# Self attention's queries in split precision: one product for both halves of the activations

## The chip, the cores and the metric

One Trainium2 chip, the same program on 8 of its cores, each with its own tokens. The metric is the device time of the slowest core in microseconds (us). A core's engines are TensorE (PE in the profile, its weight loads PEld), VectorE (DVE), ScalarE (ACT), GpSimd (POOL) and SyncE (SP, here the queue of most DMAs). They run their own instruction streams and meet in semaphores.

## The reference, cut to what matters

One layer of a decoder trunk. Ahead of the change stands half a SwiGLU, behind it windowed self attention and a convolution branch:

```python
yp = ffn_half_step(yp, ffn1_norm[l], ffn1_gate[l], ffn1_up[l], ffn1_down[l])
q, k, v, u = project_in(rmsnorm(yp, mix_norm[l]), w_in[l])   # h @ w_in, split in q | k | v | a | g
o_a = merge_by_denominator([dilated_branch_prompt(q, k, v, slopes, wdw, dil)
                            for (wdw, dil) in DILATED_BRANCHES])
```

`q` has 512 channels, and a core needs them for its 8 sample tokens and its 176 own prompt tokens. `a` and `g` make the convolution's input `u = a * sigmoid(g)`. All is fp32 to the caller.

## The kernel before, in words

**Split products.** A fp32 product is made from two halves of each operand: a weight unit `raw` (128 x 1024) becomes `wh` (high, rounded to fp32r, by ScalarE's `hi_part`) and `wl = raw - wh` (low, by a `lo_part` on GpSimd, L2189, or on VectorE, L1729). The activations become `hh` and `hl` in the same way (`norm_lo`, L1704). `three` (L695 to L697) then adds high x high, low weights x high activations, and high weights x low activations into one bank of PSUM. Channels lie on the partitions, tokens along the columns. K is 1024, that is KT = 8 tiles of 128, so a unit of 128 output channels takes 24 matmuls.

**The stage.** After the last `down` products of the first feed-forward step, TensorE makes the query units q0 to q3 (`("q", j)`, L849 ff.), 256 columns each, in banks 2, 3, 6 and 7. Then come the sum of squares of the second half of the tokens (`norm_sums(NI, 1)`, L709 and L711), the gated units a0 and g0 (392 columns, 24 matmuls each, from L695), and `turned_roots` (L736), ten tiny matmuls which read `rs`, the inverse norms. They wait for the semaphore "rstd" of both token halves, thus for the second inversion on VectorE. After them come a1, g1, a2 and so on, with transposes between.

**VectorE's order**, written out by hand in one stream: the last eight sums of the down products (L1780) with `norm_lo` between, `lo_part` of q2 and q3 (LATE_QUERIES, L1729), the inversion of the first token half (`norm_inverse(NI, 0)`, a reciprocal at L1692), `lo_part` of a0 (FIRST_GATED), then `queries(j)` for j = 0 to 3, which multiplies PSUM by `rs_all` into `qs` (L1914, 8 columns) and twice into `Qd` (L1918, 64 rows x 180), then `norm_inverse(NI, 1)`, and then the gate's products (L1974 ff.), which need g0.

**GpSimd's order**: its low parts go in the order of the units, leaving out q2, q3, a0 and the v units. Before g0 it waits until `lo_done` counts all units before g0, a0's on VectorE among them. Then g0, a1, g1, a2, g2 follow, each as soon as ScalarE's high part is there. A high part needs the raw unit (its DMA waits for the low part of the unit four loads before, which had the buffer) and the place of the unit four before (a2 takes a0's, once TensorE is done with a0). ScalarE's high part of g2 is queued behind the sigmoid of g0 and behind the copy of the turned roots.

`hf` ([P, 4, 300]) is a buffer of the feed-forward step which has no reader any more at the queries.

Of the kernel before, what the change touches and what calls it, by code (L numbers as in the profile page):

```python
# [25 lines left out]
F32R = mybir.dt.float32r  # L26
ALU = mybir.AluOpType
# [4 lines left out]
P = 128  # L32
D = 1024
KT = D // P
SEQ, NB, TS = 1024, 8, 8
# [18 lines left out]
T1 = TA + FAR  # L54
QROWS = NOWN // 2
QB = 60
QBLOCKS = -(-NOWN // QB)
# [14 lines left out]
KEYB = 10  # L72
OLDKEYS = KEYB * P
NKEY = OLDKEYS + TS
QCOLS = 256
NSTEP = CT * QBLOCKS

SLOTS = 4
# [98 lines left out]
Q_BANKS = (2, 3, 6, 7)  # L177
# [23 lines left out]
FIRST_GATED = SPLIT.index(("a", 0))  # L201
# [24 lines left out]
def decoder_layer(nc, I, O):  # L226
# [3 lines left out]
    def S(name):  # L230

        if name not in made:
            made[name] = ctx.enter_context(nc.semaphore(name))
        return made[name]
# [40 lines left out]

    R1 = keep.end
    one = Region(R1)
    hh = one("hh", [P, KT, T1], F32R)
    hl = one("hl", [P, KT, T1], F32R)
    hidh = one("hidh", [P, 4, NC, CHUNK], F32R)  # L280
    hidl = one("hidl", [P, 4, NC, CHUNK], F32R)
    R3 = one.end
# [1 line left out]
    hf = one("hf", [P, 4, CHUNK])  # L284
# [6 lines left out]
    qs = one("qs", [P, CT, TS])  # L291
    Qd = one("Qd", [P, CT, QBLOCKS, 2, QB])
# [80 lines left out]
    ps = ctx.enter_context(nc.psum_tensor("ps", [P, 8, 512], F32))  # L373

    def strip(i):
        return slice(STRIP * i, STRIP * (i + 1))
# [14 lines left out]
    def place(u):  # L391

        if u in FIRST_FFN:
            i = 2 * FIRST_FFN.index(u)
            return first_ffn[:, i], first_ffn[:, i + 1]
        slot = (OWN_UNITS + OWN_RING.index(u) if u in OWN_RING else u) % SLOTS
        return wh[:, slot], wl[:, slot]
# [39 lines left out]
    def source(u):  # L437

        n, j = SPLIT[u]
        if "_sums" in n:  # L440
            i = 2 * (j - PLAIN) + n.startswith("up")
            late = n.endswith("34")
            return wsum[:, int(late)], (S("wsum"), 4 * i + (4 if late else 3)), slice(0, KT)
        n, _, which = n.partition("_")
        m = LOAD_AT[n, 2 * j + (which == "second") if which else j]
        ks = slice(KT // 2 if which == "second" else 0, KT)
        return raw_place(m)[:, ks], raw_arrived(m), ks
# [20 lines left out]
    def conv_order():  # L468

        ops, made, last = [], [0] * CT, None  # L470
        for tiles, n in TAPS_GATED + ((CT, NCONV - sum(n for _, n in TAPS_GATED)),):
            for _ in range(n):
                left = [c for c in range(tiles) if made[c] < CONVW]
                c = min([c for c in left if c != last] or left, key=lambda c: made[c])
                ops.append((c, made[c]))
                made[c] += 1
                last = c
        return ops
# [24 lines left out]
    def head_rows(h):  # L503
        return slice(HD * (h % 2), HD * (h % 2) + HD)
# [37 lines left out]
    rs_all = rs[:, 0:NC].rearrange("p c n -> p (c n)")  # L542
# [148 lines left out]
    def _(pe):  # L691
        pe.wait_ge(S("consts"), 4)

        def three(out, w_hi, w_lo, a_hi, a_lo, first, last, more=False):
            pe.matmul(out, w_hi, a_hi, start=first, stop=False, skip_group_check=more)  # L695
            pe.matmul(out, w_lo, a_hi, start=False, stop=False, skip_group_check=more)  # L696
            return pe.matmul(out, w_hi, a_lo, start=False, stop=last, skip_group_check=more)  # L697

        def unit(n, j):

            u = SPLIT_AT[n, j]
            pe.wait_ge(lo_done, u + 1)
            return place(u)

        def norm_sums(N, c):

            out = ps[:, N.bank + c, 0:N.chunks[c][1]]
            pe.wait_ge(*N.after("added", (c + 1) * (KT - 2)))
            pe.matmul(out, ones[:], N.rs(c), start=True, stop=False)  # L709
            pe.wait_ge(*N.after("sq", (c + 1) * KT))  # L710
            pe.matmul(out, ones[:], N.square(c, KT - 1), start=False, stop=True).then_inc(N.sem("summed"), 1)  # L711
# [5 lines left out]
        for w in range(KT):  # L717
            hi, lo = unit("ck", w)
            if w >= 4:
                pe.wait_ge(S("mk_out"), w - 3)  # L720
            for k in range(KT):
                if w == 0:
                    pe.wait_ge(*NM.after("lo", k + 1))
                mm = three(ps[:, w % 4, 0:NMEM], hi[:, k], lo[:, k], mh[:, k], ml[:, k], k == 0, k == KT - 1)
# [16 lines left out]
        for k in range(KT):  # L741
            hi, lo = (w.rearrange("p k n -> p (k n)") for w in unit("cv", k))
            for m in range(MT):
                for half in range(2):
                    cols = slice(512 * half, 512 * half + 512)
                    if (k, m, half) == (0, MT - 1, 1):

                        pe.wait_ge(*N1.after("std", NC))
                    mm = three(ps[:, 4 + 2 * m + half, :], mh[:, k, m * P:(m + 1) * P], ml[:, k, m * P:(m + 1) * P],
                               hi[:, cols], lo[:, cols], k == 0, k == KT - 1)  # L750
# [92 lines left out]
        for j in range(CT):  # L843
            hi, lo = unit("q", j)
            if j == 0:
                norm_sums(NI, 0)
            if j == 2:
                pe.wait_ge(S("down_added"), NC * KT * (NF // 2))
            for k in range(KT):  # L849
                if j == 0:  # L850
                    pe.wait_ge(*NI.after("lo", k + 1))
                mm = three(ps[:, Q_BANKS[j], 0:QCOLS], hi[:, k], lo[:, k], hh[:, k, 0:QCOLS], hl[:, k, 0:QCOLS],
                           k == 0, k == KT - 1)
            mm.then_inc(S("q_done"), 1)
        norm_there(NI, 1)
        norm_sums(NI, 1)
# [70 lines left out]
        def value_products(hi, lo, j, kk, t):  # L927
            k = 2 * j + kk
            whi, wlo = (w[:, 4 * kk:4 * kk + 4].rearrange("p a n -> p (a n)") for w in (hi, lo))
            rows = slice(t * VROWS, (t + 1) * VROWS)  # L930
            if k == 0 and t == VT - 1:
                pe.wait_ge(S("k_scaled"), NC * CT)
            return three(ps[0:VROWS, t, :], hh[:, k, rows], hl[:, k, rows], whi, wlo, k == 0, k == KT - 1)
# [10 lines left out]
        for j in range(CT - 1):  # L944
            hi, lo = unit("v", j)
            for kk in range(2):
                for t in range(VT):
                    mm = value_products(hi, lo, j, kk, t)
            mm.then_inc(S("v_done"), 1)
        hi, lo = unit("v", CT - 1)  # L950
        for t in range(VT):
# [4 lines left out]
            for kk in range(2):  # L956
                mm = value_products(hi, lo, CT - 1, kk, t)
# [51 lines left out]
        for t in range(KEYB):  # L1009
            mm = pe.transpose(ps[:, t // 4, t % 4 * P:(t % 4 + 1) * P], Ss[:, t * P:(t + 1) * P], ident[:])  # L1010
            if t % 4 == 3:
                mm.then_inc(S("spt_done"), 1)
        mm = pe.transpose(ps[0:TS, 2, 2 * P:3 * P], Ss[:, OLDKEYS:NKEY], ident[:])
# [3 lines left out]
        for t in range(KEYB):  # L1017
            if t % 4 == 0:
                pe.wait_ge(S("spt_out"), t // 4 + 1)
            for c in range(CT):  # L1020
                pe.matmul(ps[strip(c), 6, 0:P], PTs[:, t, strip(c)], Vc[:, t, c * P:(c + 1) * P], start=(t == 0),
                          stop=False)
        pe.wait_ge(S("spt_out"), 4)
        for c in range(CT):
            mm = pe.matmul(ps[strip(c), 6, 0:P], PTs[0:TS, KEYB, strip(c)], vtok[0:TS, 0, c * P:(c + 1) * P],
                           start=False, stop=True)
# [82 lines left out]
        for c in range(CT):  # L1109
            mm = pe.matmul(ps[:, 3, 0:T2], ones[:], ysq[:, c], start=(c == 0), stop=(c == CT - 1))  # L1110
# [544 lines left out]
    def _(dve):  # L1655
# [34 lines left out]
        def norm_inverse(N, c):  # L1690
            dve.wait_ge(*N.after("std", c + 1))
            dve.reciprocal(N.rs(c), N.rs(c)).then_inc(N.sem("rstd"), 1)  # L1692
            dve.wait_ge(*N.after("rstd", c + 1))

        def norm_lo(N, c, k):

            i = c * KT + k
            dve.wait_ge(*N.after("hi", i + 1))
            hi = N.place(N.hi, c, k).bitcast(F32)
            if N is N1:  # L1700
                dve.tensor_tensor(N.place(N.lo, c, k), hf[:, i % 4, 0:N.chunks[c][1]], hi, ALU.subtract  # L1701
                                  ).then_inc(N.sem("lo"), 1)
            else:
                dve.scalar_tensor_tensor(out=N.place(N.lo, c, k), in0=N.place(N.src, c, k), scalar=N.gain_of(k),  # L1704
                                         in1=hi, op0=ALU.mult, op1=ALU.subtract).then_inc(N.sem("lo"), 1)
# [19 lines left out]
        def lo_part(u):  # L1725
            dve.wait_ge(hi_done, u + 1)
            src, _, ks = source(u)
            hi, lo = place(u)
            dve.tensor_tensor(lo[:, ks], src, hi[:, ks].bitcast(F32), ALU.subtract).then_inc(lo_done, 1)  # L1729
# [23 lines left out]
        for i in range(8):  # L1753
            c, k = divmod(2 * i, KT)
# [131 lines left out]
        for g in range(PLAIN, NF // 2):  # L1886
            for w in range(2):
                i = 2 * (g - PLAIN) + w
# [21 lines left out]
        def queries(j):  # L1910
            dve.wait_ge(S("q_done"), j + 1)

            bank = Q_BANKS[j]
            dve.tensor_tensor(qs[:, j], ps[:, bank, 0:TS], rs_all[:, 0:TS], ALU.mult).then_inc(S("q_out"), 1)  # L1914
            blocks = slice(TS, TS + QBLOCKS * QB)
            for i in range(2):
                rows = head_rows(i)
                dve.tensor_tensor(Qd[rows, j, :, i], ps[rows, bank, blocks].rearrange("p (b n) -> p b n", b=QBLOCKS),  # L1918
                                  rs_all[rows, blocks].rearrange("p (b n) -> p b n", b=QBLOCKS), ALU.mult
                                  ).then_inc(S("q_out"), 1)  # L1920

        dve.wait_ge(lo_done, LATE_QUERIES[0])
        for k in range(3, KT):
            norm_lo(NI, 1, k)
            if k in (3, 5):
                lo_part(LATE_QUERIES[k // 2 - 1])
        norm_inverse(NI, 0)
        lo_part(FIRST_GATED)
        dve.wait_ge(S("mem_stored"), 16)
        dve.wait_ge(S("query_blocks"), 1)  # L1930
        for j in range(CT):
            queries(j)
# [32 lines left out]
        for j in range(CT):  # L1965
# [4 lines left out]
            bank = 4 + 2 * (j % 2)  # L1970
# [394 lines left out]
```

## Time and profile before

| | us |
|---|---|
| median of 3 runs (lowest, highest) | 876.62 (876.62, 877.36) |
| the profiled execution's own time | 876.58 |
| its span on the slowest core, from the first instruction to the last | 874.8 |
| spans of the 8 cores | 872.9 to 874.8 |

| engine | busy us | share of the span |
|---|---|---|
| PE | 850.8 | 97% |
| PEld | 825.2 | 94% |
| DVE | 543.4 | 62% |
| ACT | 391.0 | 45% |
| POOL | 447.5 | 51% |

In the timelines a row has start, duration, engine, line, operation, output and inputs, shapes and count; brackets hold the engine's idle time just before and what ended it. Rows of one form that follow each other are merged (x2 and so on). Matmuls overlap, so a matmul's duration (0.28 us) is longer than the distance from one start to the next (0.12 us); the distance is what a matmul costs.

### The profile page before, as it was taken

Reading aid. Unit: us, or ns where it says so; the run is one execution under the profiler, and the core shown is the slowest. Engines: PE = TensorE matmul, PEld = TensorE weight load, DVE = VectorE, ACT = ScalarE, POOL = GpSimd, SP = SyncE. Lnnn points to the kernel's source line nnn. Section 1 sums busy time; section 2 is a strip of 40 time slices with the busy share of each in tenths; the row PEclk is TensorE's granted clock in tenths of the full one; section 3 lists DMA queues with packets and bytes.
Section 4 is the critical chain, followed back from the end, with each engine's and each line's share of the span. In section 5 each row is a group of like instructions: output and inputs, shape, how many; then the busy total and the mean of one; then the engine's idle time right before and its main releaser. Section 6 shows DMA issues by size and latency. Waiting matters only on the chain.

```text
span 874.8 us, 15119 instructions; the slowest of 8 cores (872.9 to 874.8 us)
## 1 busy us (share of the span) xinstructions
PE 850.8 (97%) x5906; PEld 825.2 (94%) x5906; DVE 543.4 (62%) x964; ACT 391.0 (45%) x715; POOL 447.5 (51%) x250
## 2 busy tenths in 40 slices
PE   4999999999999999999999999999999999999996
PEld 4989999999999999999999999978898899999996
DVE  4898773846647475474748668997434474345445
ACT  5756425344353443534437432116654564444442
POOL 0615627676686766867677643100004227666771
PEclk9999999999999999999999999999999999999999
DMA  8677203131331313314134523468768255665650
GB/s 255 221 221 192 74 25 119 55 117 49 97 105 63 123 49 98 97 51 142 50 121 154 186 97 110 146 183 237 231 210 272 97 193 191 234 226 218 217 216 36
DMA packets 36514, 126.31 MB, mean 144 GB/s; under 512 B 5089, under 2 KB 7649, under 8 KB 35329
## 3 DMA queue, kind: packets, MB, share of 16 engines
q1 hardware_dynamic: 35076, 118.65, 41.7%
q10 hardware_dynamic: 1239, 5.42, 2.4%
q0 software_dynamic: 128, 1.28, 0.4%
q8 instruction: 47, 0.77, 0.4%
q14 instruction: 24, 0.20, 0.1%
HBM read 119.16 MB, written 6.17 MB: 143 GB/s over the span
## 4 chain that ended last, share of the span: by engine, by line
PE 86%; DVE 8%; issue 2%; DMA 2%; ACT 1%; SPq 0%; DVEq 0%; ACTq 0%
PE ps L695 19%; PE ps L697 18%; PE ps L696 18%; PE ps L1061 9%; PE ps L1233 6%; PE ps L1063 4%; PE ps L1100 2%; DVE wl L1729 2%; PE ps L974 2%; DVE x L1780 2%; PE ps L940 1%; DMA early_raw<-in_split 1%; DVE hf L1713 1%; PE ps L1088 1%; DVE hl L1701 1%
## 5 line engine op out<-in xcount | busy, mean ns | idle before, releaser
L2189 POOL TENSOR_TENSOR wl<-raw,wh 128x1024 fp32r<-128x1024 f32 (+1 forms) x119 | 269.5, 2279 | 156.6 <-ACT wh L1269 129.8
L1269 ACT CAST wh<-raw 128x1024 fp32r<-128x1024 f32 (+1 forms) x148 | 146.7, 995 | 110.9 <-PE ps L697 76.6
L695 PE MATMUL ps<-hh,wh 128*128 128x300 f32 (+2 forms) x504 | 154.2, 306 | 0.8 <-DVE hl L1701 0.5
L697 PE MATMUL ps<-hl,wh 128*128 128x300 f32 (+2 forms) x504 | 153.9, 305 | 0.0
L696 PE MATMUL ps<-hh,wl 128*128 128x300 f32 (+2 forms) x504 | 153.8, 305 | 0.0
L2189 POOL TENSOR_TENSOR wl<-wsum,wh 128x1024 fp32r<-128x1024 f32 x36 | 88.7, 2474 | 70.7 <-ACT wh L1269 70.7
L695 PE MATMUL ps<-hidh,wh 128*128 128x300 f32 x352 | 106.6, 303 | 0.5
L697 PE MATMUL ps<-hidl,wh 128*128 128x300 f32 x352 | 105.7, 300 | 0.0
L696 PE MATMUL ps<-hidh,wl 128*128 128x300 f32 x352 | 105.3, 299 | 0.0
L1061 PE MATMUL ps<-h,wh 128*128 128x368 f32 x336 | 98.5, 362 | 0.0
L695 PEld LDWEIGHTS ps<-hh,wh 128*128 128x128 f32 x504 | 95.2, 189 | 1.5 <-DVE wl L1729 0.7
L696 PEld LDWEIGHTS ps<-hh,wl 128*128 128x128 f32 x504 | 94.9, 188 | 0.1
L697 PEld LDWEIGHTS ps<-hl,wh 128*128 128x128 f32 x504 | 94.9, 188 | 0.0
L697 PE MATMUL ps<-hsuml,wh 128*128 128x300 f32 x288 | 86.5, 300 | 0.0
L695 PE MATMUL ps<-hsumh,wh 128*128 128x300 f32 x288 | 86.4, 300 | 0.0
L696 PE MATMUL ps<-hsumh,wl 128*128 128x300 f32 x288 | 86.4, 300 | 0.0
L1780 DVE SCALAR_TENSOR_TENSOR x<-ps,x 128x300 f32<-128x300 f32 x176 | 77.0, 459 | 10.1 <-PE ps L697 9.7
L1063 PE MATMUL ps<-h,wl 128*128 128x184 f32 x294 | 72.5, 247 | 0.0
L1269 ACT CAST wh<-wsum 128x1024 fp32r<-128x1024 f32 x36 | 37.9, 1053 | 77.1 <-DVE wsum L1849 55.9
L2189 POOL TENSOR_TENSOR wl<-early_raw,wh 128x1024 fp32r<-128x1024 f32 x4 | 9.5, 2385 | 115.8 <-ACT wh L1269 115.8
L695 PEld LDWEIGHTS ps<-hidh,wh 128*128 128x128 f32 x352 | 66.1, 188 | 2.5 <-DVE x L1780 2.5
L696 PEld LDWEIGHTS ps<-hidh,wl 128*128 128x128 f32 x352 | 66.5, 189 | 0.0
(268 smaller groups left out, 1839.0 us busy)
## 6 DMA issues: line engine op xcount, KB each, us to landing
raw<-in_split SPq DMA_DIRECT2D x148, 512.0 KB, 4.7
wd<-in_direct SPq DMA_DIRECT2D x22, 512.0 KB, 5.0
whole<-in_whole SPq DMA_DIRECT2D x16, 512.0 KB, 7.7
Kc<-in_cache_k SPq DMA_DIRECT2D x4, 640.0 KB, 5.6
Vc<-in_cache_v SPq DMA_DIRECT2D x5, 512.0 KB, 7.2
x<-in_xT SPq DMA_DIRECT2D x4, 600.0 KB, 11.2
pb<-in_prompt_bias SPq DMA_DIRECT2D x8, 281.2 KB, 6.7
early_raw<-in_split SPq DMA_DIRECT2D x4, 512.0 KB, 8.8
```

The source lines that it names most:

```text
L695: pe.matmul(out, w_hi, a_hi, start=first, stop=False, skip_group_check=more)
L696: pe.matmul(out, w_lo, a_hi, start=False, stop=False, skip_group_check=more)
L697: return pe.matmul(out, w_hi, a_lo, start=False, stop=last, skip_group_check=more)
L974: mm = pe.matmul(ps[:, 6 + n % 2, 0:QP], vtok[:, t, c * P:(c + 1) * P], PT[:, n % 2, t], start=(t == 0), stop=(t == VT - 1))
L1061: mm = pe.matmul(out, hi[:, k], src[:, k], start=(k == 0), stop=(k == KT - 1))
L1063: pe.matmul(out[:, 0], lo[:, k], src[:, k, 0], start=False, stop=False)
L1100: mm = pe.matmul(ps[:, out_bank(w), 0:T2], tile[:, k], mixT[:, k], start=(k == 0), stop=(k == KT - 1))
L1233: mm = pe.matmul(ps[:, 4 + d // 2, d % 2 * T2:(d % 2 + 1) * T2], wt[:, d], hid2[:, f % 4], start=(f == 0 and d % 2 == 0), stop=(f == NF - ...
L1269: act.copy(place(u)[0][:, ks], src).then_inc(hi_done, 1)
L1729: dve.tensor_tensor(lo[:, ks], src, hi[:, ks].bitcast(F32), ALU.subtract).then_inc(lo_done, 1)
L1780: dve.scalar_tensor_tensor(out=x[:, d, c0:c0 + cn], in0=ps[:, 4 + j % 4, 0:cn], scalar=0.5, in1=x[:, d, c0:c0 + cn], op0=ALU.mult, op1=ALU.add
L2189: pool.tensor_tensor(lo[:, ks], src, hi[:, ks].bitcast(F32), ALU.subtract).then_inc(lo_done, 1)
```

## The change

`QCOLS` falls from 256 to 188 (8 + 3 x 60), the columns which are read afterwards. `hh` and `hl` become the two halves of one tensor, `hboth`, at the same addresses. For each k the queries take two matmuls in place of three: the high weights meet both halves of the activations in one matmul of 2 x 188 columns (the two halves side by side in the bank), and the low weights meet the high half in one of 188 columns, added to the first 188 columns of the bank. At the last k the two stand in the other order. VectorE then copies the second 188 columns out of PSUM into `hf`, adds the first 188 to them there, each step behind a semaphore, and makes `qs` and `Qd` by the same three multiplications as before, which now read `hf` in place of PSUM. The `lo_part` of a0 moves from behind the inversion of the first token half to ahead of it. Nothing else changes; the sum is the same in another order of addition.

```diff
-QCOLS = 256
+QCOLS = TS + QBLOCKS * QB
...
-    hh = one("hh", [P, KT, T1], F32R)
-    hl = one("hl", [P, KT, T1], F32R)
+    hboth = one("hboth", [P, 2, KT, T1], F32R)
+    hh, hl = hboth[:, 0], hboth[:, 1]
...
             for k in range(KT):
                 if j == 0:
                     pe.wait_ge(*NI.after("lo", k + 1))
-                mm = three(ps[:, Q_BANKS[j], 0:QCOLS], hi[:, k], lo[:, k], hh[:, k, 0:QCOLS], hl[:, k, 0:QCOLS],
-                           k == 0, k == KT - 1)
+                both = ps[:, Q_BANKS[j], 0:2 * QCOLS].rearrange("p (a n) -> p a n", a=2)
+                if k == KT - 1:
+                    pe.matmul(both[:, 0], lo[:, k], hh[:, k, 0:QCOLS], start=False, stop=False)
+                mm = pe.matmul(both, hi[:, k], hboth[:, :, k, 0:QCOLS], start=(k == 0), stop=(k == KT - 1))
+                if k < KT - 1:
+                    pe.matmul(both[:, 0], lo[:, k], hh[:, k, 0:QCOLS], start=False, stop=False)
             mm.then_inc(S("q_done"), 1)
...
             dve.wait_ge(S("q_done"), j + 1)
 
-            bank = Q_BANKS[j]
-            dve.tensor_tensor(qs[:, j], ps[:, bank, 0:TS], rs_all[:, 0:TS], ALU.mult).then_inc(S("q_out"), 1)
+            q = hf[:, j, 0:QCOLS]
+            dve.tensor_copy(q, ps[:, Q_BANKS[j], QCOLS:2 * QCOLS]).then_inc(S("q_added"), 1)
+            dve.wait_ge(S("q_added"), 2 * j + 1)
+            dve.tensor_tensor(q, ps[:, Q_BANKS[j], 0:QCOLS], q, ALU.add).then_inc(S("q_added"), 1)
+            dve.wait_ge(S("q_added"), 2 * j + 2)
+            dve.tensor_tensor(qs[:, j], q[:, 0:TS], rs_all[:, 0:TS], ALU.mult).then_inc(S("q_out"), 1)
             blocks = slice(TS, TS + QBLOCKS * QB)
             for i in range(2):
                 rows = head_rows(i)
-                dve.tensor_tensor(Qd[rows, j, :, i], ps[rows, bank, blocks].rearrange("p (b n) -> p b n", b=QBLOCKS),
+                dve.tensor_tensor(Qd[rows, j, :, i], q[rows, blocks].rearrange("p (b n) -> p b n", b=QBLOCKS),
                                   rs_all[rows, blocks].rearrange("p (b n) -> p b n", b=QBLOCKS), ALU.mult
                                   ).then_inc(S("q_out"), 1)
...
             if k in (3, 5):
                 lo_part(LATE_QUERIES[k // 2 - 1])
+        lo_part(FIRST_GATED)
         norm_inverse(NI, 0)
-        lo_part(FIRST_GATED)
         dve.wait_ge(S("mem_stored"), 16)
```

## Rows read from the trace of the kernel before

**Rows 1.** The page: busy time by engine, and the chain by engine.

```profile
PE 850.8 (97%) x5906; PEld 825.2 (94%) x5906; DVE 543.4 (62%) x964; ACT 391.0 (45%) x715; POOL 447.5 (51%) x250
PE 86%; DVE 8%; issue 2%; DMA 2%; ACT 1%; SPq 0%; DVEq 0%; ACTq 0%
```

**Rows 2.** Stretch behind the change: length, busy PE, PEld, DVE, ACT, POOL, clock, DMA.

```profile
500.00:560.00 60.00, 60.00 (x377) 59.83 (x376) 46.83 (x82) 14.44 (x20) 22.59 (x16) 1.00 0.37 116
```

**Rows 3.** Timeline of PE: from q2 to the turned roots.

```profile
482.12 0.39 PE L695 MATMUL ps<-hh,wh 128*128 128x256 f32 x1 [0.32 <-DVE wl L1729]
482.34 0.28 PE L696 MATMUL ps<-hh,wl 128*128 128x256 f32 x1
...
487.91 0.67 PE L709 MATMUL ps<-rs,ones 128*128 128x300 f32 x2
...
488.80 0.46 PE L695 MATMUL ps<-hh,wh 128*128 128x392 f32 x1
489.10 0.34 PE L696 MATMUL ps<-hh,wl 128*128 128x392 f32 x1
...
497.48 1.11 PE L736 MATMUL ps<-ident,rs 128*120 128x1 f32 x10
```

**Rows 4.** Timeline of PE: last pair of two later units in the paired form.

```profile
700.37 0.28 PE L1060 MATMUL ps<-co,wl 128*128 128x184 f32 x1
...
702.61 0.28 PE L1060 MATMUL ps<-co,wl 128*128 128x184 f32 x1
```

**Rows 5.** Timeline of DVE over the stage.

```profile
483.45 1.21 DVE L1729 TENSOR_TENSOR wl<-raw,wh 128x1024 fp32r<-128x1024 f32 x1
...
485.47 2.02 DVE L1692 RECIPROCAL rs<-rs 128x300 f32<-128x300 f32 x1
487.52 1.23 DVE L1729 TENSOR_TENSOR wl<-raw,wh 128x1024 fp32r<-128x1024 f32 x1
488.66 0.16 DVE L1914 TENSOR_TENSOR qs<-ps,rs 128x8 f32<-128x8 f32 x1
...
489.48 0.17 DVE L1914 TENSOR_TENSOR qs<-ps,rs 128x8 f32<-128x8 f32 x1
...
491.93 2.03 DVE L1692 RECIPROCAL rs<-rs 128x300 f32<-128x300 f32 x1
497.78 0.57 DVE L1974 TENSOR_TENSOR sga<-ps,rs 128x392 f32<-128x392 f32 x1 [3.82 <-PE ps L697]
```

**Rows 6.** Groups of DVE by form (busy us, mean ns of one, idle before).

```profile
L1674 DVE TENSOR_TENSOR hid<-ps,hid 128x184 f32<-128x184 f32 x22 | 7.7, 350 | 19.8 <-ACT hid L1633 19.8
...
L1942 DVE COPY U<-ps 128x408 f32<-128x408 f32 x4 | 2.3, 582 | 3.3 <-PE ps L892 3.3
```

**Rows 7.** Timeline of POOL over the stage: low parts of g0, a1, g1, a2; g2.

```profile
488.83 9.46 POOL L2189 TENSOR_TENSOR wl<-raw,wh 128x1024 fp32r<-128x1024 f32 x4 [6.07 <-DVE wl L1729]
499.99 2.39 POOL L2189 TENSOR_TENSOR wl<-raw,wh 128x1024 fp32r<-128x1024 f32 x1 [1.70 <-ACT wh L1269]
```

**Rows 8.** Timeline of ACT: high parts of g1 and of a2.

```profile
488.39 1.05 ACT L1269 CAST wh<-raw 128x1024 fp32r<-128x1024 f32 x1 [1.61 <-DMA raw<-in_split]
...
493.45 1.05 ACT L1269 CAST wh<-raw 128x1024 fp32r<-128x1024 f32 x1 [3.60 <-PE ps L697]
```

**Rows 9.** Timeline of POOL, short windows in the feed-forward step: two neighbours.

```profile
355.12 1.30 POOL L2189 TENSOR_TENSOR wl<-raw,wh 128x512 fp32r<-128x512 f32 x1
...
356.38 2.85 POOL L2189 TENSOR_TENSOR wl<-raw,wh 128x1024 fp32r<-128x1024 f32 x1
```

**Rows 10.** Timeline of DVE, the same stretch: two neighbours with both inputs in SBUF.

```profile
355.67 1.30 DVE L1844 TENSOR_TENSOR wsum<-raw 128x512 f32<-128x512 f32 x1 [0.23 <-issue]
356.89 2.88 DVE L1846 TENSOR_TENSOR wsum<-raw 128x512 f32<-128x512 f32 x1
359.70 0.68 DVE L1849 TENSOR_TENSOR wsum<-wsum,raw 128x512 f32<-128x512 f32 x1
```

**Rows 11.** Timeline of PE: the first product, and the longest idle time after it.

```profile
12.75 0.55 PE L695 MATMUL ps<-mh,wh 128*128 128x256 f32 x1 [12.75 <-DVE wl L1729]
...
17.79 0.28 PE L697 MATMUL ps<-ml,wh 128*128 128x256 f32 x1
...
671.29 0.37 PE L1170 MATMUL ps<-ident,Xb 88*128 88x88 f32 x2 [0.95 <-DVE Xb L2104]
```

## The prediction, made before the changed kernel ran

> **What bounds the kernel now.** I read the page first: TensorE is busy 97% of the span, and the chain which ended last is 86% TensorE and 8% VectorE [rows 1]. So a microsecond counts if it is on TensorE, or where TensorE waits for VectorE. The table by stretch says which of the two holds behind the change: from 500 to 560 us TensorE is busy all 60 us, VectorE 47 [rows 2]. What delays TensorE ahead of that stretch reaches the end in full, since nothing there has spare time to take it back. Then I read the four engines' timelines side by side from 475 to 500 us. On TensorE two places matter. Query unit q2 starts at 482.12 after a wait of 0.32 us for its low part from VectorE, and the turned roots start at 497.48, at once behind g0 [rows 3]. On VectorE the second inversion begins at 491.93 and takes 2.03, so the roots are there at 493.96, 3.5 us before TensorE asks; then VectorE idles 3.82 us [rows 5]. That slack is what the change spends. On GpSimd four low parts of 2.36 us each (9.46 / 4) run without a gap from 488.83 on, over the whole time in which VectorE makes the queries [rows 5, 7].
>
> **TensorE's part.** Now a query matmul of 256 columns costs (487.91 - 482.34) / 47 = 0.1185 us, one of 392 columns (497.48 - 489.10) / 47 = 0.178 [rows 3], thus 0.00044 us a column. A query unit is 24 x 0.1185 = 2.84 us. The new form has its like in the output projection of cross attention, where the two halves also lie apart: 2.24 us for a unit of 8 pairs of 368 and 184 columns [rows 4]. With 12 columns more a pair, 8 x 12 x 0.00044 = 0.04: 2.28 us. That is 0.56 us less a unit, 2.25 us for the four. Bounds: not under 32 x 564 x 0.00044 = 7.9 us for all four, not over the 11.4 of now.
>
> Most of it is not gained. q2 waits for VectorE already, and VectorE's work up to there depends on nothing that the queries do, so q2 stays at 482.12: the 1.13 us of q0 and q1 become wait. A start behind a wait costs 0.22 where 0.12 is usual (482.12 to 482.34) [rows 3], so q2 ends at 482.12 + 0.10 + 2.28 = 484.50. The low part of q3 ends at 483.45 + 1.21 = 484.66 [rows 5], and q3 runs from 484.72 to 487.10. Now it ends at 487.91, so 0.81 us is gained. The sums of squares take 0.89 (487.91 to 488.80) [rows 3], and a0 can start at 487.99.
>
> **The moved low part.** a0's low part now ends at 487.52 + 1.23 = 488.75, hard before a0 starts at 488.80 [rows 3, 5]: without the move it would eat the gain. Moved, it runs from 485.47 to 486.70 (its high part was made while q2's wait lasted), and the first inversion ends where the low part does now: VectorE reaches the queries at 488.66 as before. The move costs VectorE nothing, and a0, g0 end at 487.99 + 8.68 = 496.67. But GpSimd's g0 is queued behind this low part and follows it by 0.08 (488.75 to 488.83) [rows 5, 7]: GpSimd starts at 486.78 and takes g0 to 489.14, then a1, then g1 (its high part ends at 489.44), then a2 (its high part comes 0.81 us earlier with TensorE, 492.64 to 493.69) [rows 7, 8]. g2's high part stands behind g0's sigmoid and the roots, so GpSimd has four operations here and then stops.
>
> **VectorE's part.** A query took 489.48 - 488.66 = 0.82 us [rows 5]. It gains a copy and an addition, both behind a semaphore. The nearest rows are 350 ns for 184 columns with PSUM, and 582 for a copy of 408 [rows 6]: 1.03 ns a column, so 355 ns each at 188, and with the semaphore about 0.38 and 0.39. That makes 1.59 us a query, 6.36 for four, and the roots 488.66 + 6.36 + 2.03 = 497.05 instead of 493.96. Against TensorE's 496.67 that alone would cost only 0.4 of the 0.8 gained.
>
> **The multiplications, however, change sides.** They now read both inputs from SBUF. What such an operation does beside GpSimd is seen in the feed-forward step [rows 9, 10]. A GpSimd low part of 512 columns ran from 355.12 to 356.42. VectorE's sum from 355.67 needs 0.68 alone, and took 1.30: it ended 0.55 after GpSimd. GpSimd's next one, from 356.38, took 2.85 instead of 2.36: it waited for that sum. VectorE's next sum, from 356.89, took 2.88, until 359.77, 0.54 behind the end of GpSimd's. So the two exclude each other for whole instructions, and if both have more to do they alternate. The query multiplications of now have one input in PSUM, and run at 0.82 us a query in the middle of four low parts: they don't wait. The Trainium skill says the same ("SBUF — State Buffer", section "Who interferes with whom": a VectorE operation with two SBUF inputs and a GpSimd operation that reads SBUF lock each other out, and the later one is fully blocked); without this rule the sum would be the 0.4 us gain of the paragraph above.
>
> So: copy and addition of query 0 go to 489.43. GpSimd took a1 at 489.14 and holds until 491.50. `qs` (about 0.1) runs then, g1 takes 491.6 to 493.95, the first `Qd` runs to 494.15, a2 takes until 496.5, the second `Qd` ends at 496.75. One query has met three low parts. GpSimd is empty now, queries 1 to 3 take 3 x 1.59 = 4.77 to 501.5, and the second inversion 2.03: roots at 503.55, TensorE at 503.6. That is 6.1 us later than 497.48. If `qs` asks first instead, ahead of g0's end, one place in the alternation shifts and it is 502.95, 5.5 us later. If VectorE kept its turn over all three multiplications, queries 0, 1 and 2 would each wait once, and the roots come at 502.35: 4.9 us. I take 6.1, as the alternation of rows 9 and 10 has it. Nobody else is hurt: SP's loads stand on low parts that come no later, and VectorE's later work has slack.
>
> **The clock.** TensorE then idles from 496.67 to 503.6, 6.9 us, which happens nowhere in this kernel once it has started. Rows show two levels. Behind the idle 12.75 us of the start, the 256-column matmuls stand 0.213 us apart up to 17.8 (1.2 GHz), then 0.1185 (2.4 GHz); the longest later wait, 0.95 us, leaves the clock up [rows 11]. The 23 steps of the start took 5.04 us where 2.73 would do, 0.10 of it the restart: 2.2 us lost. Bounds: 0 and 2.2, perhaps 3 if the low level lasts longer; I take 2.1, as 6.9 us is several times the wait that did nothing. The Trainium skill ("TensorE: Matmul & The Clock Gate", section "Part 1: The HAM clock gate") has idleness bring the low level back, which the runs can show here.
>
> **The sum**, on the profiled execution's 876.58 (its span 874.8, 1.8 around it; the median of the runs is 876.62, the same): + 6.1 + 2.1 = 884.8.
>
> **Rivals.** (1) The lock as above and the clock stays up, or VectorE keeps its turn: + 4.9 to + 6.1, that is 881.5 to 882.7. For it: no row shows a wait between 1 and 12 us. Against: the alternation is plain in rows 9 and 10. (2) Not slower: the multiplications don't wait, because they are small (half the partitions, 180 columns), or because GpSimd's low parts are by chance elsewhere. The place is the second inversion. Up to a query stage of 496.67 - 2.03 - 0.05 - 488.66 = 5.93 us TensorE never waits and the time is 876.58 - 0.8 = 875.8; at the 6.36 worked out it is 876.2. It decides from there: each further microsecond is one of the total. Against it, four low parts fill exactly this time. (3) The change doesn't do what it says on TensorE: the paired matmul costs as much as three. Then a0 starts at 488.8, but the roots are still set by VectorE: 884.8 minus nothing, so this rival can't be told by the time. (4) A real gain would need q2's low part earlier, for all 2.25 us; nothing in the change does that: 874.3.
>
> **How the numbers follow.** A measurement of this kernel tells 0.2%, 1.75 us, from no change. Forecast (lock, alternation, low clock) 0.55, between 883.3 and 887; rival 1 0.27, from 880 to 883.3; rival 2 0.10, which is "same"; rival 4 and other gains 0.03; the rest, slower by less or more than the range, 0.05. Range 880.0 to 887.0. Faster 0.03, same 0.10, slower 0.87.
>
> **What would show it.** The pairs 0.285 us apart and q3's end near 487.1; low parts of g0 to a2 from 486.8 to 496.5; in query 0 three multiplications of 2 us each, and 0.1 to 0.35 in the later ones; TensorE idle some 7 us before L736, put down to the reciprocal; matmuls of 392 columns twice as far apart behind it. I am wrong if the multiplications keep 0.34 us beside GpSimd, or if TensorE's wait is short.

## The result, and the profile after

| | before | changed |
|---|---|---|
| profiled execution, us | 876.58 | 885.28 |
| span of the slowest core | 874.8 | 883.5 |
| median span of the cores, die 0 and die 1 | 873.6, 873.9 | 882.4, 882.3 |
| ratio to before, 95% interval | | 1.0097 [1.0081, 1.0113] |

The changed kernel is slower by 0.97%, some 8.5 us. The median over all its five executions, 904.94, says something else: in three of them two cores ran at a lower clock, and the ratio leaves those out, as does all that follows.

The page of the changed kernel, busy time by engine, TensorE's clock in 40 slices, and the chain:

```profile
PE 852.6 (97%) x5874; PEld 826.5 (94%) x5874; DVE 558.9 (63%) x972; ACT 390.5 (44%) x715; POOL 447.1 (51%) x250
...
PEclk9999999999999999999999899999999999999999
...
PE 83%; DVE 10%; issue 3%; DMA 2%; ACT 1%; SPq 1%; POOL 0%; DVEq 0%; ACTq 0%
```

TensorE has 32 matmuls less than in [rows 1], VectorE is busy 15.5 us more, and one slice in the middle has a lower clock. VectorE's share of the chain rose from 8% to 10%. Who waited for whom on TensorE (us in total, times, longest), the three largest:

```profile
PE ps L695 <- DVE wl L1733: 12.7, 2, 12.5
PE ps L736 <- DVE rs L1696: 5.6, 1, 5.6
...
PE ps L855 <- DVE wl L1733: 1.7, 2, 1.3
```

The first is the start of the kernel, as before. The second is new: the turned roots wait for the second inversion. The timeline of PE around it (it answers to [rows 3]; the profiled core is another, all its times are some 0.15 us later at the start of the queries):

```profile
475.02 0.74 PE L709 MATMUL ps<-rs,ones 128*128 128x300 f32 x2
...
475.88 0.56 PE L855 MATMUL ps<-hboth,wh 128*128 128x376 f32 x1
...
478.07 0.27 PE L854 MATMUL ps<-hboth,wl 128*128 128x188 f32 x1
...
480.32 0.28 PE L854 MATMUL ps<-hboth,wl 128*128 128x188 f32 x1
...
481.25 0.44 PE L855 MATMUL ps<-hboth,wh 128*128 128x376 f32 x1 [0.46 <-DVE wl L1733]
...
485.06 0.44 PE L855 MATMUL ps<-hboth,wh 128*128 128x376 f32 x1 [1.27 <-DVE wl L1733]
...
488.22 0.56 PE L695 MATMUL ps<-hboth,wh 128*128 128x392 f32 x1
...
502.80 2.16 PE L736 MATMUL ps<-ident,rs 128*120 128x1 f32 x10 [5.62 <-DVE rs L1696]
504.82 0.67 PE L695 MATMUL ps<-hboth,wh 128*128 128x392 f32 x1
505.29 0.53 PE L696 MATMUL ps<-hboth,wl 128*128 128x392 f32 x1
505.62 0.53 PE L697 MATMUL ps<-hboth,wh 128*128 128x392 f32 x1
```

The first sums of squares of the kernel before, for the same distance:

```profile
474.87 0.74 PE L709 MATMUL ps<-rs,ones 128*128 128x300 f32 x2 [0.18 <-POOL rs L2197]
```

A query unit takes 480.32 - 478.07 = 2.25 us, so the pairs do what they are meant to. TensorE waits for q2 and q3 instead, and gets from the first sums to a0 in 488.22 - 475.02 = 13.20 us, where it took 488.80 - 474.87 = 13.93. After g0 it stands still for 5.62 us ahead of L736. Behind that, matmuls of 392 columns are 0.33 us apart, not 0.178. The timeline of DVE over the queries (answers to [rows 5]):

```profile
489.00 0.35 DVE L1918 COPY hf<-ps 128x188 f32<-128x188 f32 x1
489.38 0.35 DVE L1920 TENSOR_TENSOR hf<-ps,hf 128x188 f32<-128x188 f32 x1
489.77 2.08 DVE L1922 TENSOR_TENSOR qs<-hf,rs 128x8 f32<-128x8 f32 x1
491.78 2.80 DVE L1926 TENSOR_TENSOR Qd<-hf,rs 64x180 f32<-64x180 f32 x2
494.61 0.35 DVE L1918 COPY hf<-ps 128x188 f32<-128x188 f32 x1
495.00 0.35 DVE L1920 TENSOR_TENSOR hf<-ps,hf 128x188 f32<-128x188 f32 x1
495.39 1.47 DVE L1922 TENSOR_TENSOR qs<-hf,rs 128x8 f32<-128x8 f32 x1
496.79 0.71 DVE L1926 TENSOR_TENSOR Qd<-hf,rs 64x180 f32<-64x180 f32 x2
...
500.71 2.03 DVE L1696 RECIPROCAL rs<-rs 128x300 f32<-128x300 f32 x1
```

and the four low parts on POOL meanwhile (answers to [rows 7]):

```profile
487.10 9.74 POOL L2197 TENSOR_TENSOR wl<-raw,wh 128x1024 fp32r<-128x1024 f32 x4 [3.18 <-DVE wl L1733]
```

An 8-column multiplication takes 2.08 us: it starts to wait at 489.77, in the middle of GpSimd's second low part, and is done at 491.85, when that is. One of the next two waits for the third, the `qs` of query 1 for the fourth, until 496.86; GpSimd is through at 496.84. From there on every multiplication has its normal length. The copies and additions between them, which have one input in PSUM, take 0.35 us beside the same low parts. The last view is the table by stretch (length, busy PE, PEld, DVE, ACT, POOL, clock, DMA):

```profile
487.44:502.80 15.36, 9.74 (x54) 9.17 (x53) 14.76 (x23) 3.80 (x4) 9.40 (x4) 0.90 0.65 178
502.80:509.80 7.00, 7.00 (x25) 7.00 (x26) 1.58 (x3) 1.64 (x3) 2.38 (x1) 0.50 0.06 7
509.80:520.00 10.20, 10.20 (x59) 10.14 (x59) 2.88 (x5) 3.40 (x5) 3.84 (x2) 1.00 0.29 100
```

TensorE's granted clock falls while it waits (0.90 over the first stretch), is at 0.50, the 1.2 GHz level, for 7.0 us after it, and then at 2.4 GHz again.

### The profile page after: what moved, and what is told of

Read it like the earlier page. It is cut to its first block, busy times and chain, and to the rows that moved or that the text cites. A ratio compares the mean times of both kernels' runs of the same rounds, so it can differ in the third digit from the quotient of the medians.

```text
span 883.5 us, 15063 instructions; the slowest of 8 cores (880.5 to 883.5 us)
## 1 busy us (share of the span) xinstructions
PE 852.6 (97%) x5874; PEld 826.5 (94%) x5874; DVE 558.9 (63%) x972; ACT 390.5 (44%) x715; POOL 447.1 (51%) x250
## 4 chain that ended last, share of the span: by engine, by line
PE 83%; DVE 10%; issue 3%; DMA 2%; ACT 1%; SPq 1%; POOL 0%; DVEq 0%; ACTq 0%
PE ps L695 17%; PE ps L697 17%; PE ps L696 17%; PE ps L1065 9%; PE ps L1237 6%; PE ps L1067 3%; PE ps L1104 2%; DVE wl L1733 2%; PE ps L1092 2%; DMA raw<-in_split 2%; DVE x L1784 2%; PE ps L978 2%; PE ps L944 1%; DVE hboth L1708 1%; DVE rs L1696 1%
## 5 line engine op out<-in xcount | busy, mean ns | idle before, releaser
L695 PE MATMUL ps<-hboth,wh 128*128 128x300 f32 (+1 forms) x472 | 146.0, 309 | 0.5 <-DVE hboth L1705 0.5
L697 PE MATMUL ps<-hboth,wh 128*128 128x300 f32 (+1 forms) x472 | 145.8, 309 | 0.0
L696 PE MATMUL ps<-hboth,wl 128*128 128x300 f32 (+1 forms) x472 | 145.7, 309 | 0.0
L695 PEld LDWEIGHTS ps<-hboth,wh 128*128 128x128 f32 x472 | 90.0, 191 | 0.8 <-issue 0.7
L696 PEld LDWEIGHTS ps<-hboth,wl 128*128 128x128 f32 x472 | 89.6, 190 | 0.1
L697 PEld LDWEIGHTS ps<-hboth,wh 128*128 128x128 f32 x472 | 89.6, 190 | 0.0
```

## The experiments

Two distances on TensorE serve as measure, each the mean of the 8 cores in the profiled execution, from the first row of a line in the timeline to the first of the other: A, from the first sum of squares (L709) to the turned roots (L736), which holds the queries, a0, g0 and the wait; and B, from the roots to the first transposes of a0's channels, that is over the ten small matmuls of the roots and the 24 of a1, which shows the clock.

| kernel | A, us | B, us | ratio to before, 95% interval |
|---|---|---|---|
| before | 22.6 (22.3 to 22.9) | 5.35 | 1 |
| changed | 27.6 (27.3 to 27.9) | 8.45 (7.9 to 8.8) | 1.0097 [1.0081, 1.0113] |
| queries_only | 29.4 | 8.2 (7.8 to 8.6) | 1.0115 [1.0095, 1.0135] |
| move_only | 22.4 | 5.35 | 0.9995 [0.9984, 1.0005] |
| sum_in_psum | 22.2 | 5.45 | 0.9998 [0.9988, 1.0008] |
| pe_kept_busy | 27.6 | 5.44 | 1.0059 [1.0042, 1.0075] |
| three_188 | 22.5 | 5.35 | 1.0007 [0.9997, 1.0017] |
| low_first_only | 22.6 | 5.35 | 1.0000 [0.9990, 1.0009] |
| three_188_first | 21.4 | 5.35 | 0.9985 [0.9975, 0.9994] |
| pairs_copied_by_act | 20.8 | 5.44 | 0.9986 [0.9976, 0.9996] |

**The sum in PSUM (sum_in_psum).** The test of the main cause: the same instructions in the same order, only the operands lie elsewhere.

```diff
-            dve.tensor_tensor(q, ps[:, Q_BANKS[j], 0:QCOLS], q, ALU.add).then_inc(S("q_added"), 1)
+            both = ps[:, Q_BANKS[j], 0:QCOLS]
+            dve.tensor_tensor(both, both, q, ALU.add).then_inc(S("q_added"), 1)
...
-            dve.tensor_tensor(qs[:, j], q[:, 0:TS], rs_all[:, 0:TS], ALU.mult).then_inc(S("q_out"), 1)
+            dve.tensor_tensor(qs[:, j], both[:, 0:TS], rs_all[:, 0:TS], ALU.mult).then_inc(S("q_out"), 1)
...
-                dve.tensor_tensor(Qd[rows, j, :, i], q[rows, blocks].rearrange("p (b n) -> p b n", b=QBLOCKS),
+                dve.tensor_tensor(Qd[rows, j, :, i], both[rows, blocks].rearrange("p (b n) -> p b n", b=QBLOCKS),
```

> The changed kernel, but the addition writes its sum back into PSUM and the three multiplications of a query read it there, so each VectorE operation has one input in SBUF at most; counts, sizes and semaphores are the same. Theory of the lock: a query takes 1.6 us at any time, the roots come near 497.2, TensorE waits under 0.6 us and its clock stays up: 876.3, that is 9 us less than the changed kernel. Rival, the length of VectorE's work and its semaphores: 885, as the changed kernel.

Its profiled execution took 876.19. DVE's timeline over the first query, and POOL's:

```profile
489.50 0.35 DVE L1918 COPY hf<-ps 128x188 f32<-128x188 f32 x1
489.89 0.36 DVE L1921 TENSOR_TENSOR ps<-ps,hf 128x188 f32<-128x188 f32 x1
490.28 0.17 DVE L1923 TENSOR_TENSOR qs<-ps,rs 128x8 f32<-128x8 f32 x1
490.37 0.71 DVE L1927 TENSOR_TENSOR Qd<-ps,rs 64x180 f32<-64x180 f32 x2
491.10 0.35 DVE L1918 COPY hf<-ps 128x188 f32<-128x188 f32 x1
...
495.92 2.03 DVE L1696 RECIPROCAL rs<-rs 128x300 f32<-128x300 f32 x1
```

```profile
487.61 9.46 POOL L2198 TENSOR_TENSOR wl<-raw,wh 128x1024 fp32r<-128x1024 f32 x4 [3.18 <-DVE wl L1733]
```

GpSimd works all the time, and nothing waits: 1.60 us a query, four in 6.42 (489.50 to 495.92), where the changed kernel took 11.71 (489.00 to 500.71). The lock (the two engines excluding each other for whole instructions) is 5.3 us of VectorE's time, and without it the whole loss of 8.5 us is gone. The copy, the addition and their semaphores leave TensorE waiting 0.3 us for the roots, on every core; the forecast without the lock had 0.4.

**The two halves of the change, each by itself (queries_only, move_only).** Both undo or do the swap of two lines:

```diff
-        lo_part(FIRST_GATED)
         norm_inverse(NI, 0)
+        lo_part(FIRST_GATED)
```

for queries_only against the changed kernel, and the reverse of it against the kernel before for move_only.

> The changed kernel with the low part of a0 put back behind the first inversion. Theory of the lock (a VectorE operation with both inputs in SBUF and a GpSimd low part exclude each other): GpSimd's four low parts move back to 488.8 to 498.3, so the multiplications meet all four of them instead of three and the roots come about 1 us later than in the changed kernel: 886 to 887. Rival, the added copy and addition alone are what delays: GpSimd doesn't matter, the second inversion ends about 497.1 and the time is 876.6.

> The kernel before with only the low part of a0 moved ahead of the first inversion. Theory of the lock: the query multiplications read PSUM and wait for nobody, though GpSimd starts 2 us earlier; TensorE is where it was, 876.5. Rival, it is GpSimd's earlier start that hurts VectorE whatever the operands are: 880 or more.

Without the move the kernel took 887.03 in its profiled execution, 1.75 more, and A is 1.8 us longer. As expected the multiplications met four low parts in place of three, but the fourth cost 1.8 us and not 1 (DVE's timeline; in each of the first four rows one operation waited):

```profile
490.47 1.82 DVE L1922 TENSOR_TENSOR qs<-hf,rs 128x8 f32<-128x8 f32 x1
492.21 2.79 DVE L1926 TENSOR_TENSOR Qd<-hf,rs 64x180 f32<-64x180 f32 x2
...
495.81 1.48 DVE L1922 TENSOR_TENSOR qs<-hf,rs 128x8 f32<-128x8 f32 x1
497.22 2.77 DVE L1926 TENSOR_TENSOR Qd<-hf,rs 64x180 f32<-64x180 f32 x2
...
500.79 0.17 DVE L1922 TENSOR_TENSOR qs<-hf,rs 128x8 f32<-128x8 f32 x1
500.87 0.70 DVE L1926 TENSOR_TENSOR Qd<-hf,rs 64x180 f32<-64x180 f32 x2
```

The stage took VectorE 489.70 to 503.21, 13.5 us; and a0 waited 0.55 us for its low part, which I had foreseen as "without the move it would eat the gain". The move by itself changes nothing that can be measured, with GpSimd 2 us earlier. So in these runs GpSimd's place mattered to the multiplications when both their inputs lay in SBUF, and not when one lay in PSUM.

**TensorE kept busy (pe_kept_busy).** The changed kernel, with the wait filled:

```diff
         gated(0, 1)
+        pe.wait_ge(*NI.after("std", NC))
+        for _ in range(28):
+            pe.matmul(ps[:, 1, 0:TA], place(0)[0][:, 0], hh[:, 0, 0:TA], start=True, stop=True)
         pe.wait_ge(*NI.after("rstd", NC))
```

> The changed kernel, with 28 matmuls of 392 columns whose results nobody reads (28 x 0.178 = 5.0 us) ahead of TensorE's wait for the roots. Theory of the clock (the low level behind the wait costs 3.3 of the 8.7 us): the clock stays up, the roots come at the same time, 882.0. Rival, the 3.3 us behind the wait are a backlog of the other engines: 885.3 as the changed kernel.

881.51 in the profiled execution. The timeline of PE, and the table by stretch:

```profile
496.47 5.08 PE L915 MATMUL ps<-hboth,wh 128*128 128x392 f32 x28
502.25 1.21 PE L736 MATMUL ps<-ident,rs 128*120 128x1 f32 x10 [0.71 <-DVE rs L1699]
503.32 0.43 PE L695 MATMUL ps<-hboth,wh 128*128 128x392 f32 x1
503.59 0.34 PE L696 MATMUL ps<-hboth,wl 128*128 128x392 f32 x1
```

```profile
486.88:502.25 15.37, 14.67 (x81) 14.09 (x80) 14.78 (x23) 4.45 (x5) 9.41 (x4) 1.00 0.62 190
502.25:507.70 5.45, 5.45 (x34) 5.40 (x35) 1.59 (x3) 1.65 (x3) 2.39 (x1) 1.00 0.00 0
```

A is that of the changed kernel, so the roots come no earlier. But the clock stays at 1.00, B falls from 8.45 to 5.44, and the ratio from 1.0097 to 1.0059. The clock's share is 3 to 4 us of the loss: the difference of the two profiled executions is 3.8, that of B 3.0, that of the ratios 3.3. The loss that is left, 0.59% or 5.2 us, is what A grew by (5.0).

**What TensorE's part is worth (three_188, low_first_only).** Each is one edit of the kernel before:

```diff
-QCOLS = 256
+QCOLS = TS + QBLOCKS * QB
```

```diff
+        for u in LATE_QUERIES:
+            lo_part(u)
         for k in range(3, KT):
             norm_lo(NI, 1, k)
-            if k in (3, 5):
-                lo_part(LATE_QUERIES[k // 2 - 1])
```

> The kernel before with 188 columns in place of 256 and still three products, no halves to add and no move. If a matmul of 188 columns costs its columns (188 x 0.00044 us and some overhead, about 0.09 us), a query unit takes 24 x 0.09 = 2.2 us, as little as the pairs do, and VectorE gets no work. The time stays 876.6 all the same, as a0 waits for its low part (488.75). If three short matmuls are dearer than the pairs, the distance between them is near 0.12 us as at 256 columns.

> The kernel before with the low parts of q2 and q3 ahead of the last five low parts of the activations on VectorE. TensorE loses its wait for q2 (0 to 0.3 us), then waits for a0's low part, which stays where it is: 876.5. Rival: VectorE's order here matters by itself, over 1 us either way.

Neither moves the time, as each leaves a0 waiting for its own low part. The distance between matmuls missed my figure. PE's timeline of three_188:

```profile
476.59 0.27 PE L695 MATMUL ps<-hh,wh 128*128 128x188 f32 x1
476.70 0.28 PE L696 MATMUL ps<-hh,wl 128*128 128x188 f32 x1
476.81 0.27 PE L697 MATMUL ps<-hl,wh 128*128 128x188 f32 x1
476.92 0.28 PE L695 MATMUL ps<-hh,wh 128*128 128x188 f32 x1
```

They are 0.11 us apart, so a unit is 2.7 us, hardly less than the 2.84 of 256 columns; the pair's form, 2.25, is the better one for TensorE.

**Two versions that ought to be faster (three_188_first, pairs_copied_by_act).** The first joins the two edits above with the moved low part of a0. The second is sum_in_psum with the low parts of q2 and q3 first, and the copy given to ScalarE, which has time there:

```diff
-            dve.tensor_copy(q, ps[:, Q_BANKS[j], QCOLS:2 * QCOLS]).then_inc(S("q_added"), 1)
-            dve.wait_ge(S("q_added"), 2 * j + 1)
+            dve.wait_ge(S("q_half"), j + 1)
...
+            for done in {("q", 1): (0, 1), ("q", 2): (2,), ("q", 3): (3,)}.get((n, j), ()):
+                act.wait_ge(S("q_done"), done + 1)
+                act.copy(hf[:, done, 0:QCOLS], ps[:, Q_BANKS[done], QCOLS:2 * QCOLS]).then_inc(S("q_half"), 1)
```

> 188 columns and three products, the low parts of q2 and q3 first, a0's low part ahead of the inversion. My sum: TensorE no longer waits for q2 or q3, the queries end near 484.9, the sums of squares wait for the last low part of the activations (485.5), and a0 starts at 486.7 in place of 488.8: 2.0 us less, 874.6. Rival, the gain is eaten by the wait for the second inversion: it ends at 493.96 and TensorE asks at 495.4, so it should not be.

> The changed kernel made good: ScalarE copies the low half out of PSUM into SBUF, VectorE adds the two into PSUM and multiplies from there, and the low parts of q2 and q3 come first. VectorE's query takes 0.82 + 0.39 = 1.21 us, the second inversion ends at 488.66 + 4.84 + 2.03 = 495.5, TensorE asks at 486.7 + 8.7 = 495.4: 2.0 us less than before, 874.6. If the lock were not the cause of the loss, a time near 880 or more would be left.

Both beat the kernel before, by 0.15% and 0.14%, that is 1.2 to 1.3 us where I had said 2.0. The gain is small, but both intervals end below 1. For three_188_first the reason is the 0.11 us: the queries and the first sums fill A without a wait, 21.4 us on every core, 1.2 less than before. For pairs_copied_by_act A is 1.8 us less, near the 2.0. PE's timeline on its slowest core shows what is late next:

```profile
486.80 0.77 PE L709 MATMUL ps<-rs,ones 128*128 128x300 f32 x2 [0.32 <-DVE hboth L1711]
496.81 1.21 PE L736 MATMUL ps<-ident,rs 128*120 128x1 f32 x10
```

The second sums wait for VectorE's last low part of the activations, and the roots for nobody. Why 1.2 and not 1.8 us reach the end wasn't followed up; the interval (0.9976 to 0.9996, that is 0.4 to 2.1 us) holds both.

## Why the prediction was right, and where not

The forecast was 884.8, the profiled execution took 885.28, inside the range. Two of its terms were off, in opposite directions: the delay of the roots was put too high, the clock too low. That the sum came within 0.5 us is in part luck.

**TensorE's part: right at a0, less so on the way.** A unit of 2.28 us was forecast and 2.25 measured. That q0's and q1's gain turns into waiting, and 0.8 us are left at a0, held: 0.7 us, on the profiled cores and in the mean of all. How the waiting was shared out did not hold. The forecast had 1.45 us for q2 (1.13 + 0.32) and 0.06 for q3; on the mean of the cores q2 waited 1.0, and q3 waited 0.64 on four cores, 1.27 on the profiled one and under 0.1 on three. On the profiled one the low part of q3 took 1.85 us and not 1.21, and GpSimd's last sums of squares, with their inputs in SBUF too, ran over its start:

```profile
483.15 1.85 DVE L1733 TENSOR_TENSOR wl<-raw,wh 128x1024 fp32r<-128x1024 f32 x1
```

```profile
477.21 6.71 POOL L2205 TENSOR_TENSOR rs<-rs,sqt 128x300 f32<-128x300 f32 x6
```

They end at 483.92; on the seven cores with 1.21 they are over before q3's low part begins. This isn't the change's doing: move_only has such a core too. The low part of q2 took 1.85 us on every core, before the change as well (480.21 to 482.06 there), always beside these sums. So the same lock seems to stand ahead of the queries too, with 0.64 us in the low part that q2 waits for; no run tried to remove it. A reading of the prediction was off, without effect: a0's high part was made from 482.07 to 484.06, while q2 ran, and not during q2's wait.

**The moved low part: right.** VectorE reached the queries at 489.00, GpSimd began its four low parts 1.9 us ahead of that, as worked out.

**The copy and the addition: right.** 0.39 us each, 1.60 us a query in sum_in_psum.

**The multiplications against GpSimd: the mechanism was right, its size was not.** I had query 0 meet three low parts, one for each multiplication, 6.5 us in all. It was 5.3: `qs` waited for a1's, but the first `Qd` slipped in right behind it, ahead of GpSimd's next; the second `Qd` waited for g1's; a2's ran beside the copy and the addition of query 1 and held only its `qs` for the rest. The two `Qd` of query 0, which the timeline above merges, by themselves:

```profile
491.78 0.33 DVE L1926 TENSOR_TENSOR Qd<-hf,rs 64x180 f32<-64x180 f32 x1
```

```profile
492.14 2.44 DVE L1926 TENSOR_TENSOR Qd<-hf,rs 64x180 f32<-64x180 f32 x1
```

The step that failed is the one which says that the two alternate instruction by instruction. With an operation of 8 columns in the chain they don't: here two of VectorE's went through in one turn, and in queries_only too, twice. The rows on which it rested were operations of 512 columns. Whether the shortness of `qs` is the reason wasn't tried. So the roots came at +5.0 us (A, mean of the cores), +5.2 on the slowest, and not at +6.1.

**The clock: right that it falls, too cheap.** I took 2.1 us from the start of the kernel, where the low level lasted 5 us. Here it lasted 7.0 us behind the wait on the slowest core, and cost 3.1 us in B on the mean of the cores (8.45 - 5.35). The 3 that I had named as a bound was the right value. The sentence of the Trainium skill ("TensorE: Matmul & The Clock Gate", section "Part 1: The HAM clock gate") that idleness brings the low level back holds in this trace: at the end of 5.6 us without work the granted clock was 0.50.

On the slowest cores the roots start 502.80 - 497.48 = 5.3 us later (0.15 of it from ahead of the queries), and B is 8.68 - 5.35 = 3.3 us longer: 8.6 of the 8.7 us between the two profiled executions.

**The rivals.** That the multiplications don't wait fell with the changed kernel's own trace, and sum_in_psum showed that its sum (876.2) was right for a kernel in which they don't: 876.19. The clock staying up fell with the 0.50. That VectorE keeps its turn over all three multiplications of a query, 4.9 us, came near to the +5.0 by its number and not by its mechanism: query 0 waited twice, query 1 once, query 2 not at all. That the pairs don't pay fell with 2.25 us. The gain of all 2.25 us needed q2's low part earlier, and the changed kernel did wait for it; in pairs_copied_by_act, which has it earlier, A is 1.8 us shorter.

## What to carry to other kernels

Before giving VectorE an operation with both inputs in SBUF, look what GpSimd does in that stretch: the operation's own length says little then, as an 8-column one took 2.08 us. Keeping one of the two inputs in PSUM freed the same sequence of these waits, and the additions that wrote there took 0.36 us in place of 0.35. A stall of TensorE costs more than its length, if the clock falls in it: here 5.6 us of standing still cost 3 more behind it. And a saving on TensorE ahead of a hand-written order of low parts was worth nothing here (three_188) until that order was changed along with it (three_188_first).

## What I hadn't expected of the hardware

Three matmuls of 188 columns with new weights each stand 0.11 us apart, though by the column (188 x 0.00044 us) they would need 0.08. In the changed kernel a pair of 376 and 188 columns takes 0.282 us, where three of 188, the same 564 columns, take 0.336. The weight loads (PEld) start 0.11 us apart in three_188, and 0.11 and 0.18 us apart in turn in the changed kernel, so it may be the loads that hold short matmuls apart; no run tried that. And the low clock behind the wait of 5.6 us had no fixed length: 7.0 us on the slowest core, 5.3 to 7.3 on the eight, where the start of the kernel, after 12.75 us in which TensorE had done nothing, had 5.
